# Score products of two key groups issued as a pair on the two row halves of TensorE

**Profile.** How to read it: one execution, slowest core, us unless ns; L and a number is a source line. 1 busy time by engine, 2 the same in 40 slices (tenths; PEclk the granted TensorE clock), 3 DMA queues, 4 the chain that set the end, 5 groups by cost and what they waited for, 6 DMA issues and landing times. The chain is left out here.

```text
span 1070.1 us, 16101 instructions
## 1 busy us (share of the span) xinstructions
PE 1049.0 (98%) x5603; PEld 867.0 (81%) x5603; DVE 595.6 (56%) x1271; ACT 473.3 (44%) x1057; POOL 484.1 (45%) x276
## 2 busy tenths in 40 slices
PE   7999999999999999999999999999999999999997
PEld 6888888888888888888888888887788888777785
DVE  6777847767737635522122123837866655544567
ACT  6654346655643431431332133443434444445444
POOL 5786412423336784775575476447222122103230
PEclk9999999999999999999999999999999999999999
DMA  7554441222106354442541625614213111100011
GB/s 215 148 141 112 116 113 51 60 70 60 40 22 188 94 177 138 119 157 88 168 137 59 211 76 167 173 37 108 70 31 89 31 41 50 30 20 21 21 69 79
DMA packets 168438, 101.61 MB, mean 95 GB/s; under 512 B 30936, under 2 KB 161324, under 8 KB 167340
## 3 DMA queue, kind: packets, MB, share of 16 engines
q1 hardware_dynamic: 168204, 100.59, 32.2%
q10 hardware_dynamic: 160, 0.07, 0.0%
HBM read 95.64 MB, written 3.16 MB: 92 GB/s over the span
## 5 line engine op out<-in xcount | busy, mean ns | idle before, releaser
L1290 POOL TENSOR_TENSOR wlo<-stage,whi 128x1024 fp32r<-128x1024 f32 (+1 forms) x105 | 274.2, 2617 | 216.5 <-ACT whi L785 208.4
L2311 PE MATMUL ps<-hhi,whi 128*128 128x512 f32 (+1 forms) x728 | 306.5, 421 | 1.1 <-DVE zs L1588 0.6
L2311 PE MATMUL ps<-hhi,wlo 128*128 128x512 f32 (+1 forms) x728 | 296.3, 407 | 0.0
L2311 PE MATMUL ps<-hlo,whi 128*128 128x512 f32 (+1 forms) x728 | 288.4, 400 | 0.0
L2311 PEld LDWEIGHTS ps<-hhi,whi 128*128 128x128 f32 (+1 forms) x728 | 137.0, 188 | 35.0 <-issue 5.1
L785 ACT ACTIVATE whi<-stage 128x1024 fp32r<-128x1024 f32 x104 | 109.7, 1056 | 119.6 <-PE ps L2311 87.5
L2311 PEld LDWEIGHTS ps<-hhi,wlo 128*128 128x128 f32 (+1 forms) x728 | 137.1, 188 | 29.6 <-issue 6.3
L1390 POOL TENSOR_TENSOR wlo<-stage,whi 128x1024 fp32r<-128x1024 f32 (+3 forms) x40 | 73.8, 1847 | 192.7 <-ACT whi L1072 192.7
L2311 PEld LDWEIGHTS ps<-hlo,whi 128*128 128x128 f32 (+1 forms) x728 | 137.0, 188 | 26.3 <-issue 1.9
L2311 PE MATMUL ps<-ahi,whi 128*128 128x512 f32 x312 | 122.2, 392 | 0.9 <-DVE xT L1774 0.9
L2311 PE MATMUL ps<-ahi,wlo 128*128 128x512 f32 x312 | 122.1, 391 | 0.0
(11 more groups left out here) (399 smaller groups left out, 1716.8 us busy)
## 6 DMA issues: line engine op xcount, KB each, us to landing
stage<-dn_w_in SPq DMA_DIRECT2D x32, 512.0 KB, 4.1
stage<-mlp_w_up SPq DMA_DIRECT2D x32, 512.0 KB, 4.6
stage<-mlp_w_down SPq DMA_DIRECT2D x32, 512.0 KB, 5.2
mod_w<-ada_w SPq DMA_DIRECT2D x8, 1536.0 KB, 6.7
stage<-w_in SPq DMA_DIRECT2D x17, 512.0 KB, 3.8
gcrow<-gc_rows SPq DMA_DIRECT2D x16, 256.0 KB, 3.7
stage<-dn_w_out SPq DMA_DIRECT2D x8, 512.0 KB, 3.3
stage<-w_in SPq DMA_DIRECT2D x9, 256.0 KB, 2.8
```

Of the source, the lines that this page charges most:

```text
L1290: pool.tensor_tensor(wlo[:, slot, 0:ks, 0:cols], stage[:, slot, 0:ks, 0:cols], whi[:, slot, 0:ks, 0:cols], ALU.subtract).then_inc(s["w_lo" ...
L2311: mm = pe.matmul(bank, w[:, slot, k - ks[0], 0:width], x[:, k], start=(i == 0), stop=(i == len(todo) - 1))
```

**Old kernel.**

| what | value |
|---|---|
| median of 3 runs | 1072.51 us (1072.12 to 1072.76) |
| profiled execution, its time | 1071.9 us |
| its span in the trace | 1070.1 us |
| PE busy over the span | 1049.0 us (98%) |
| DVE, ACT, POOL busy | 56%, 44%, 45% |
| granted PE clock | 0.998 of full |
| first attention's scores (line 3058, kz) | 740.4 to 938.2 us, 128 records |
| PE busy, 839 to 939 us | 99.24 us of 100 |
| DVE, ACT busy, 839 to 939 us | 60.95, 44.64 us |

**Computes.**

```python
qg = rope(q).reshape(B, S, G, HPG, dk)              # G = 2, HPG = 4, dk = 64
s = jnp.einsum('bnqghd,bnkgd->bnghqk', qw, kband) * scale
p = masked_softmax(s, mask)
o = jnp.einsum('bnghqk,bnkgd->bnqghd', p, vband)
o = g[..., 0:1] * o_cmp + g[..., 1:2] * o_slc + g[..., 2:3] * o_win
```

**Patch.** The order of steps becomes head pair, branch, query tile and group, the group fastest, so that steps 2n and 2n+1 are the two groups of one query tile. On even steps PE issues both score products, each over its own 64 rows, into the two score banks; on odd steps of the first attention it issues none. The pair waits for the exponent of the step before it (`at_exp >= i`); a single product waited for that of the step before the last (`at_exp >= i - 1`). The second attention's scores stay as they were. Everything else follows the new order of steps.

```diff
-    return 4, 1 if Z_FIRST <= i < N_NSA and i % 4 else 2
+    return 4, 1 if Z_FIRST <= i < N_NSA and i // 2 % 4 else 2
...
             if i < N_NSA:
-                return "nsa", i // 16, i // 8 % 2, i // 4 % 2, i % 4
+                return "nsa", i // 16, i // 8 % 2, i % 2, i // 2 % 4
             return "mla", (i - N_NSA) // 4, None, None, i % 4
...
+            def score_pair(i):
+                kind, e, b, _, qt = step_key(i)
+                if i:
+                    pe.wait_ge(s["at_exp"], i)
+                if qt == 0:
+                    after(pe, "dve", f"post {('ks', 'kw')[b]}")
+                    after(pe, "dve", f"post q{e}")
+                for g in range(2):
+                    pe.matmul(ps[:, 2 + g, 0:(qt + 1) * P], q2T[group(g), e, qt * P:(qt + 1) * P],
+                              kz[b][group(g), g, 0:(qt + 1) * P], start=True, stop=True).then_inc(s["at_s"], 1)
+
             def scores(i):
                 kind, e, b, g, qt = step_key(i)
-                if i >= 2:
-                    pe.wait_ge(s["at_exp"], i - 1)
-                bank = ps[:, 2 + i % 2, :]
-                if kind == "nsa":
...
-                    q, k = q2T[:, e, qt * P:(qt + 1) * P], kz[b][:, g, 0:(qt + 1) * P]
...
-                pe.matmul(bank[:, 0:(qt + 1) * P], q, k, start=True, stop=True).then_inc(s["at_s"], 1)
+                pe.wait_ge(s["at_exp"], i - 1)
...
             for i in range(N_STEPS + 3):
+                if i < N_NSA and i % 2 == 0:
+                    score_pair(i)
+                if N_NSA <= i < N_STEPS:
+                    scores(i)
                 if i < N_STEPS:
-                    scores(i)
                     fill(i, step_fill(i)[0])
                     jobs(i)
```

More of the change, by code:

```diff
@@ L1170, in turned @@
             def turned(i):
-                keys = (i % 4 + 1) * P
+                keys = (step_key(i)[4] + 1) * P
                 act.wait_ge(s["at_t"], i + 1)
@@ L2093, in most @@
             def most(i):
-                qt = i % 4
+                qt = step_key(i)[4]
                 dve.wait_ge(s["at_s"], i + 1)
@@ L3040, in jobs @@
                     turn_mla(4 + (75, 83, 91).index(i))
+            def score_pair(i):
[8 more added lines that the diff above has]
+                              kz[b][group(g), g, 0:(qt + 1) * P], start=True, stop=True).then_inc(s["at_s"], 1)
             def scores(i):
                 kind, e, b, g, qt = step_key(i)
-                if i >= 2:
-                    pe.wait_ge(s["at_exp"], i - 1)
-                bank = ps[:, 2 + i % 2, :]
-                if kind == "nsa":
-                    if qt == 0 and g == 0:
-                        after(pe, "dve", f"post {('ks', 'kw')[b]}")
-                        after(pe, "dve", f"post q{e}")
-                    q, k = q2T[:, e, qt * P:(qt + 1) * P], kz[b][:, g, 0:(qt + 1) * P]
[L3052 to L3057, removed]
-                pe.matmul(bank[:, 0:(qt + 1) * P], q, k, start=True, stop=True).then_inc(s["at_s"], 1)
+                pe.wait_ge(s["at_exp"], i - 1)
+                if qt == 0:
+                    after(pe, "dve", f"q ready {e}")
+                    after(pe, "act", f"ev k up {e // 2}")
+                    pe.wait_ge(s["kr_in"], 64)
+                pe.matmul(ps[:, 2 + i % 2, 0:(qt + 1) * P], qm[:, e % 4, qt * P:(qt + 1) * P], km[:, e % 4, 0:(qt + 1) * P],
+                          start=True, stop=True).then_inc(s["at_s"], 1)
             def turned(i):
-                qt = i % 4
+                qt = step_key(i)[4]
                 pe.wait_ge(s["at_exp"], i + 1)
```

**Forecast.** TensorE, busy 99.24 of 100 us between 839 and 939 us, was taken to set the pace. New waits of 13 us less 9.5 us of overlap made about 3 us slower: 1075 us, range 1063 to 1084.

**Outcome.** Slower: a run takes 2.0% more time than it did.

The changed kernel took 1096.55 us (median of 4 runs, 1087.99 to 1106.42) against 1072.63 us; the ratio is 1.0197 (95% interval 1.0159 to 1.0234), so it is about 21 us slower; whether that is more or less than 2% is open. The forecast was 1075 us, 1063 to 1084. One run, the slowest (1106.4 us at a clock of 0.973), is left out of the ratio as a slow run, though nothing on record sets it apart in kind from the next; the other three took 1088.0, 1091.5 and 1101.6 us at a mean granted clock of 0.994, 0.991 and 0.976, where the kernel before had 0.998 in its profiled execution. The profiled execution is the fastest, so its trace shows the least of the clock's share.

A forecast was written before the change was run, and what follows sets the result against it.

The forecast's parts named there:

- The forecast's sum: Whole kernel: 13 us of new TensorE waits less 9.5 us gained by overlap, about 3 us slower; slower had chance 0.46.
- the waits behind side work: VectorE's other jobs in even turns were to add perhaps 6 us to TensorE's waits.
- The gain: Paired score products on TensorE: with passes issued in order, a quarter is saved by overlap, about 9.5 us.
- the 38 us: TensorE's time for 64 score products, about 2.4 us over the four query tiles, roughly in proportion to the keys.
- The waits: TensorE waits for the odd step's exponent, which VectorE's older combination and other jobs delay: together 13 us.
- The regular waits of the pair: TensorE's odd turn is shorter than VectorE's and ScalarE's chain: 0.2 to 0.5 us in three of four pairs, about 7 us.
- 2.2 less 1.8 to 2.05 us: For three key tiles, combine to exponent with gaps takes some 2.2 us; TensorE's odd turn has 1.8 to 2.05 us of work.
- The strongest way to the other side: Both halves run wholly side by side, 19 us gained against 13 lost, ending near 1066 us; faster had chance 0.38.

**Why the prediction was wrong.**

The change made the kernel slower, about 21 us (ratio 1.0197, 1.0159 to 1.0234), because a pair of score products needs the exponent of the step just before it, and VectorE takes that step's maximum only behind an older step's addition and its side work. TensorE, which sets the pace, waited 18.4 us in the stage instead of 1.8 us, and behind some of these pauses its clock fell. The forecast's sum failed in two terms: the clock, which it put at nothing and which took some 9 to 11 us, and the waits behind side work, put at 6 us, which came to 13.5. With VectorE taking both maxima of a pair first, and nothing else changed, the kernel took 1078.2 us instead of 1096.6 us. With the pair kept and only its row halves undone it took 1097.9 us with the same waits; with the new order alone and no pair it took 1074.1 us, against 1072.6 us before.

- **The gain.** The prediction held that passes issued in order would let only a quarter of the pair overlap, worth 9.5 us. That step is wrong in its mechanism: a 512-key pair took 1.06 us and a single half-row product 1.05 us, so the second product is free and half of the 38 us, 19 us, is saved. Missing from the sum was the price of going from full rows to half rows and back, which a kernel with 64 half-row products, none of them paired, showed as 0.34 us each: 11 us for 32 pairs. Net that is 8 us, near the forecast 9.5 by chance; at equal clock the pair on half rows was 6 to 8 us faster than the pair on all rows.
- **The waits.** The mechanism was forecast (the odd step's maximum behind the combination and the side work of the even turn), and the size was not. The regular waits of the pair, the ten of 0.2 to 0.9 us in 13 pairs from 875 us on, come to 4.9 us; 7 were forecast for all 32 pairs, from 0.2 to 0.5 us each in three pairs of four (the forecast's own terms, 2.2 less 1.8 to 2.05 us, give 0.15 to 0.4). The side work was put at "perhaps" 6 us; the eight waits before 870 us, where it lies, come to 10.6 us, and with 2.9 us before transposes it is 13.5 us; of this the waits before transposes belong to the new order, which without the pair had 3.2 us of them. The split between regular waits and side work goes by their place and was not measured apart. In all 18.4 against 13 us. The longest wait, 2.90 us at 779 us, had 2.1 us of side jobs ahead of the odd step's mask: without them it would be 0.8 us, the size of a regular wait, so there they went to TensorE whole. That this holds for every such job is not shown.
- **The clock.** It was not in the sum at all. The three runs compared took 1088.0, 1091.5 and 1101.6 us at a mean clock of 0.994, 0.991 and 0.976, 13.6 us more for 0.018 less clock; carried on to the 0.998 of before, that is about 1085 us, which puts the clock at some 9 us on average. The trace gives a second estimate: the profiled execution, the fastest, lost 5.1 us to the lower clock, and the three runs took 5.7 us more than it on average, 11 us together if that too is clock. In that execution the stage grew by 14.9 us, of which 16.6 more waits, less 8 gained, and 5.1 of clock make 13.7; the last 1 us is open. Without the clock the time would have been 1083 to 1085 us, at the edge of the range (1084); with it the time left the range and is as spread as it is.
- **Was the clock the pauses' doing?** With half rows undone and the pair kept it fell just so (0.990 to 0.994). With the long pauses taken away, by both maxima first and the side work of the compressed branch cut to a few columns, three of four runs had 0.998 and the kernel took 1068.2 us, 2.4 us less than the kernel before with the same cut (1070.7 us), and the clock stayed full throughout the stage. So half rows are not needed for the fall, and with them it need not come. Not every pause brought it: of the ten waits of 2.0 to 2.9 us in the profiled stages (three in the changed kernel, four with the pair on all rows, one with the new order alone, two with both maxima first), six had a fall with them or within 2 us behind them, and four, one of 2.9 us among them, had none. And it fell without a pause: once in the stage with half rows unpaired (6.8 us at half clock), and at about 700 us, ahead of the stage, in four of eight profiled executions, the new order on full rows among them, each time behind a run of one-column products. That long pauses bring the fall is therefore likely but not shown alone; what decides it is left open.
- **The strongest way to the other side**, both halves wholly side by side and 1066 us, had its condition met and its time missed: the overlap was whole (1.06 us for a pair against 1.05 us for one product), and the price of half rows (11 us), the waits beyond the 13 us that it had put in (18.4 us) and the clock ate it.

**What to carry to other kernels.**

A saving on the engine that sets the pace is worth what the tightened waits leave of it: when two issues become one, write down which result each now needs and how many turns earlier, and follow that result through the other engines' program order, side jobs included, at their whole length. Take the first-needed work first on those engines; here moving one call gave back 14 of 21 us. A pause of 2 us or more on TensorE should be entered twice, once as time and once as a chance of lower clock behind it: here six of ten such waits had one.

**What the runs showed of the hardware.**

- Two float32 products on the two row halves, two passes each and issued one product after the other, ran wholly side by side: 1.06 us for the pair, 1.05 us for one (512 columns).
- A trip from full rows to half rows and back cost 0.34 us: 0.14 on the product and 0.20 on what followed it, whether one product or two ran in it; at 128, 256 and 384 columns the product's part was 0.13 to 0.14 us too. For 128 columns, where a full-row product took 0.28 us in the chain of the kernel before, pairing therefore saves nothing (0.42 us for the pair and 0.20 us behind it, against 0.56 us).
- The granted clock fell to half (1.2 for 2.4 GHz) at six of ten pauses of 2.0 to 2.9 us or within 2 us behind them, and stayed there for 3 to 20 us, though TensorE was busy nearly throughout. It also fell with no pause, behind runs of one-column products: at 747.1 us in one kernel and at about 700 us in four, where the same products in the other four brought no fall.
